# Projecting the first two blocks of a hybrid decoder layer together, with other loads and another end

### What is the reference?

```python
def layer(x, c, ...):
    mod = (jax.nn.silu(c) @ w_ada + b_ada)[:, None, :]
    sh1, sc1, g1, sh2, sc2, g2 = jnp.split(mod, N_MOD, axis=-1)
    h = rmsnorm(x, norm1_g) * (1 + sc1) + sh1
    m, gla_new, conv_new = mixer(h, gla_state, conv_state, ...)
    x = x + g1 * m
    h = rmsnorm(x, norm2_g) * (1 + sc2) + sh2
    f = jnp.square(jax.nn.relu(h @ w_up)) @ w_down
    return x + g2 * f, gla_new, conv_new
# mixer
    q, k, v, gz, r, bg, cg, hin = jnp.split(h @ w_in, idx, axis=-1)
    logd = log_sigmoid(gz @ w_gate_up + b_gate) / GATE_NORM
    o, gla_new = gla_recurrence(q * DK ** -0.5, k, v, logd, gla_state)
    o = rmsnorm(o, gla_norm_g) * silu(r)
    yc = bg * conv3(cg * hin)
    out = concat([o, yc]) @ w_out
```

### What was edited?

The steps 0 and 1 of each engine's stream become one hand-written sequence in which the projections of blocks 0 and 1 alternate, block 1 one group behind block 0. Block 1's squares and norm get a buffer of their own (where w_out goes later). The first block's output projection moves into step 2, and the later modulation parts come in threes in steps 2 and 3 and a pair in step 4. Two loads of constants join the load of the vectors, x of block 1 is loaded right behind that of block 0, and x of block 2 after the fourth group of w_in. In the last block's final norm the last square goes into the sum by a second matmul, ScalarE multiplies by final_g, and VectorE does four multiplies, each with a store of its own.

```diff
+MODS = {2: (4, 5, 6), 3: (7, 8, 9), 4: (10, 11)}
+        def xtp(i):
+            return WO0 if i == 1 else XT
 # TensorE
             mod(2, 6)
             mod(3, 7)
-            e.wait_ge(sem("s_c4"), 16)
-            for n in range(NB + 1):
+            nss(1, 3)
+            e.wait_ge(sem("s_c1"), 16)
+            gz(0)
+            vproj(0)
+            hproj(0, 0)
+            hproj(0, 1)
+            gate(0)
+            gz(1)
+            vproj(1)
+            cproj(0, 0)
+            cproj(0, 1)
+            hproj(1, 0)
+            hproj(1, 1)
+            rproj(0, 0)
+            rproj(0, 1)
+            cproj(1, 0)
+            cproj(1, 1)
+            kqproj(0, 0)
+            kqproj(0, 1)
+            kt_att(0)
+            gate(1)
+            rproj(1, 0)
+            rproj(1, 1)
+            kv(0)
+            bproj(0, 0)
+            bproj(0, 1)
+            e.wait_ge(sem("a_el"), 4)
+            nss(2, 4)
+            omm(0)
+            ss(0, 1)
+            kqproj(1, 0)
+            kqproj(1, 1)
+            bproj(1, 0)
+            bproj(1, 1)
+            for n in range(2, NB + 1):
...
+                    if n == 2:
+                        outp(0, 1)
                     bproj(n, 0)
...
+                    e.wait_ge(sem("q_addf"), 41)
                     e.wait_ge(sem("a_fl"), 5)
+                    e.matmul(pbs[7][:, 0:T], lhsT=ones_f, rhs=naccf[:, 0:T], start=True, stop=False)
+                    e.wait_ge(sem("a_sqf"), 48)
+                    e.matmul(pbs[7][:, 0:T], lhsT=ones_f, rhs=rl[1][:, 0:T], start=False, stop=True).then_inc(sem("p_fs"), 1)
 # ScalarE
             nsq(0)
+            nsq(1)
             nln(0, 0)
-            for n in range(NB + 1):
+            nln(1, 3)
+            gzc(0)
+            vc(0)
+            hc(0)
+            elc(0)
+            eqc(0)
+            gzc(1)
+            vc(1)
+            hc(1)
+            erc(0, 0)
+            erc(0, 1)
+            nsq(2)
+            kzc(0)
+            elc(1)
+            erc(1, 0)
+            eqc(1)
+            erc(1, 1)
+            nln(2, 4)
+            osq(0)
+            ors(0)
+            for n in range(2, NB + 1):
...
+                if b == 5:
+                    e.wait_ge(sem("a_sqf"), 8 * b + j + 1)
+                    e.activation(out=x, in_=x, func=AF.Copy, scale=vec[:, VF + j:VF + j + 1]).then_inc(sem("a_xg"), 1)
 # VectorE
-            gate_weights()
             modv(0, 4)
             modv(1, 5)
             modscale(0, VN1, 2)
             nm(0)
+            nm(1)
             modv(2, 6)
             modv(3, 7)
+            gate_weights()
             spread_wgz()
...
-            for kc in range(8):
-                yf(5, kc)
+            for q in range(4):
+                e.wait_ge(sem("a_xg"), 2 * q + 2)
+                x = x8[:, 2 * q:2 * q + 2, :]
+                e.tensor_tensor(out=x, in0=x, in1=V(naccf[:, 0:1], [[0, 2], [1, T]]), op=ALU.mult).then_inc(sem("d_y"), 1)
 # GpSimd
-            for q in (4, 5):
-                e.wait_ge(sem("p_mod"), q - 3)
-                ada(q)
+            e.wait_ge(sem("s_c1"), 16)
+            tree(0)
+            tree(1)
+            hadd(0)
+            hadd(1)
+            ada(4)
+            ada(5)
+            e.wait_ge(sem("q_h"), 4)
             e.dma_start(out=fl(WO0, 4096, BF16), in_=w_out[0]).then_inc(sem("s_wo"), 16)
             e.dma_start(out=fl(WO0 + 8192, 4096, BF16), in_=w_out[1]).then_inc(sem("s_wo"), 16)
+            ada(6)
...
 # SyncE
-                    e.wait_ge(sem("s_w%d" % (i + 2)), 16)
+                    e.wait_ge(sem("s_w%d" % (2 * i - 1)), 16)
...
             xload(0)
-            e.dma_start(out=scan_s, in_=scand).then_inc(sem("s_c2"), 16)
+            xload(1)
             e.dma_start(out=fl(ZA, 256), in_=w_gu).then_inc(sem("s_c3"), 16)
-            e.dma_start(out=ident, in_=cbd[:, 0:128]).then_inc(sem("s_c4"), 16)
-            e.dma_start(out=fl(NAF + 2560, 256, BF16), in_=cbd[:, 128:384]).then_inc(sem("s_c5"), 16)
-            xload(1)
             xload(2)
             xload(3)
+            e.dma_start(out=scan_s, in_=scand).then_inc(sem("s_c2"), 16)
```

More of the change, by code:

```diff
@@ L35, in nk, with VBK, RBK, QBK @@
     return BT[i] // 128
+def VBK(n):
+    return 6 if n == 1 else 0
+def RBK(n):
+    return 6 if n == 0 else 0 if n == 1 else 2
+def QBK(n):
+    return 2 if n == 0 else 0
 def CH(i):
@@ L304, in nss @@
                 e.wait_ge(sem("q_tree"), i + 1)
-                e.matmul(pbs[bank][:, 0:BT[i]], lhsT=ones_f, rhs=fl(XT, BT[i]), start=True, stop=True).then_inc(sem("p_nss"), 1)
+                e.matmul(pbs[bank][:, 0:BT[i]], lhsT=ones_f, rhs=fl(xtp(i), BT[i]), start=True, stop=True).then_inc(sem("p_nss"), 1)
             def gz(n):
@@ L320, in vproj @@
                 w_ready(n, 0)
+                if n == 1:
+                    e.wait_ge(sem("d_mod"), 4)
                 for k in range(nk(n)):
[L322 to L325, removed]
+                    if n >= 2 and k == 0:
+                        e.wait_ge(sem("d_q"), 2 * n)
+                    elif n >= 2:
+                        e.wait_ge(sem("d_k"), n)
                     for kc in range(8):
-                        ins = e.matmul(pbs[k][:, :], lhsT=hTb[n % 2][:, kc, k * 128:(k + 1) * 128], rhs=wv[:, kc, :], start=(kc == 0),
+                        ins = e.matmul(pbs[VBK(n) + k][:, :], lhsT=hTb[n % 2][:, kc, k * 128:(k + 1) * 128], rhs=wv[:, kc, :], start=(kc == 0),
                                        stop=(kc == 7))
@@ L334, in kt_att @@
                 e.wait_ge(sem("d_k"), m + 1)
-                wait_pos(e, "d_out", 4 * m)
+                if m == 0:
+                    e.wait_ge(sem("d_mod"), 4)
+                    e.wait_ge(sem("d_sr"), 2)
+                elif m == 1:
+                    e.wait_ge(sem("d_om"), 2)
+                else:
+                    e.wait_ge(sem("d_out"), 4 * m)
                 for k in range(nk(m)):
@@ L350, in hproj @@
                     w_ready(n, 1)
-                wait_pos(e, "d_yc", 2 * (n - 1) + half + 1 if n else 0)
+                if n >= 2:
+                    e.wait_ge(sem("d_yc"), 2 * (n - 1) + half + 1)
+                elif n == 1:
+                    e.wait_ge(sem("a_h"), half + 1)
+                elif half:
+                    e.wait_ge(sem("a_nln"), 2)
                 chunk2(n, wh, 2 * half, 2 + half).then_inc(sem("p_h"), 1)
@@ L381, in cproj @@
                     e.wait_ge(sem("a_v"), CH(n + 1))
+                if n == 1:
+                    e.wait_ge(sem("d_u"), half + 1)
                 chunk2(n, wc_, 2 * half, half).then_inc(sem("p_C"), 1)
@@ L410, in rproj @@
                     w_ready(n, 3)
-                e.wait_ge(sem("a_h"), 2 * n + half + 1)
-                chunk2(n, wr, 2 * half, 2 + half).then_inc(sem("p_r"), 1)
+                if n == 0:
+                    e.wait_ge(sem("a_v"), CH(1) + half + 1)
+                elif n == 1:
+                    e.wait_ge(sem("d_u"), 2 + half + 1)
+                else:
+                    e.wait_ge(sem("a_h"), 2 * n + half + 1)
+                chunk2(n, wr, 2 * half, RBK(n) + half).then_inc(sem("p_r"), 1)
             def ss(m, n):
@@ L436, in bproj @@
                     w_ready(n, 5)
-                e.wait_ge(sem("d_sr"), 2 * n + half + 1)
+                if n == 0 and half == 0:
+                    e.wait_ge(sem("d_q"), 2)
+                elif n == 0:
+                    e.wait_ge(sem("d_k"), 1)
+                elif n == 1:
+                    e.wait_ge(sem("d_yc"), half + 1)
+                else:
+                    e.wait_ge(sem("d_sr"), 2 * n + half + 1)
                 chunk2(n, wb, 2 * half, 2 + half).then_inc(sem("p_B"), 1)
@@ L725, in kmask, with gzc, vc @@
                              scale=vec[:, VSM + s:VSM + s + 1]).then_inc(sem("a_km"), 1)
+            def gzc(n):
+                T = BT[n]
+                e.wait_ge(sem("p_gz"), n + 1)
+                wait_pos(e, "p_gate", n)
+                e.activation(out=gzt[:, 0:T], in_=pbs[4][:, 0:T], func=AF.Copy).then_inc(sem("a_gz"), 1)
+            def vc(n):
+                for k in range(nk(n)):
+                    e.wait_ge(sem("p_v"), CH(n) + k + 1)
+                    if k == 0 and n >= 2:
+                        e.wait_ge(sem("p_o"), CH(n - 1))
+                    if k == 0 and n - 2 == IS:
+                        e.wait_ge(sem("p_kvs"), 16)
+                    e.activation(out=v_bf[n % 2][:, k, :], in_=pbs[VBK(n) + k][:, :], func=AF.Copy).then_inc(sem("a_v"), 1)
@@ new lines, in kzc @@
+            def kzc(m):
+                e.wait_ge(sem("p_kt"), m + 1)
+                wait_pos(e, "p_KV", PC(m))
+                if m == 0:
+                    e.wait_ge(sem("q_ms"), 1)
+                if m == IS + 1:
+                    e.wait_ge(sem("d_km"), 8)
+                kp = r4(pb5b[:, 0:256 * nk(m)], 2 * nk(m), 2)
+                for hh in range(2):
```

(131 more changed lines are left out.)

193 lines of the change are left out of this document (103 added, 90 removed).

### Where does the old version spend its time?

The page is one execution under the profiler, slowest core; times in us unless marked ns, Lnnn a source line. Parts: engine busy times, 40 slices in busy tenths (PEclk is TensorE's granted clock), DMA queues, the critical chain, the costliest instruction groups (busy, mean ns, idle before and its releaser), DMA issues.

```text
span 889.1 us, 16966 instructions; the slowest of 8 cores (872.9 to 889.1 us)
## 1 busy us (share of the span) xinstructions
PE 813.7 (92%) x6093; PEld 565.7 (64%) x6102; DVE 408.3 (46%) x863; ACT 315.9 (36%) x624; POOL 235.5 (26%) x254
## 2 busy tenths in 40 slices
PE   0267999999899999899999999999999999999995
PEld 0145888888677777656655656565656565665884
DVE  0324757658739573834323632353144515431622
ACT  1033534623635333533333442244135313521411
POOL 4422454443345443302231021112102120202001
PEclk9999999999988888889999999999999999999998
DMA  9999966283231404898892300030002001100101
GB/s 158 192 173 210 176 158 101 82 179 96 97 98 49 143 20 88 137 190 141 195 161 50 143 2 1 1 142 1 1 36 107 2 1 58 62 1 1 72 2 48
DMA packets 22594, 79.47 MB, mean 89 GB/s; under 512 B 2160, under 2 KB 13296, under 8 KB 15984
## 3 DMA queue, kind: packets, MB, share of 16 engines
q0 software_dynamic: 5328, 37.78, 26.1%
q1 hardware_dynamic: 17184, 40.60, 13.2%
HBM read 96.04 MB, written 20.12 MB: 131 GB/s over the span
## 4 chain that ended last, share of the span: by engine, by line
PE 79%; DMA 12%; issue 2%; POOL 2%; DVE 2%; ACT 2%; another core or an unknown queue 1%; DVEq 0%; POOLq 0%; ACTq 0%; SPq 0%
PE pb L528 24%; PE pb L546 22%; PE pb L286 16%; PE pb L463 7%; DMA mem<-w_in 5%; DMA mem<-w_down 4%; PE pb L327 3%; DMA x1d<-mem 2%; PE pb L426 2%; DMA mem<-x1d 1%; PE pb L316 1%; PE pb L299 1%; PE pb L556 1%; POOL mem L1256 0%
## 5 line engine op out<-in xcount | busy, mean ns | idle before, releaser
L528 PE MATMUL pb<-mem 128*128 128x384 bf16 (+1 forms) x1536 | 243.0, 320 | 0.0
L546 PE MATMUL pb<-mem 128*128 128x384 bf16 (+1 forms) x1536 | 237.6, 317 | 1.6 <-DMA mem<-w_down 1.6
L528 PEld LDWEIGHTS pb<-mem 128*128 128x128 bf16 x1536 | 151.5, 99 | 90.4 <-issue 2.5
L546 PEld LDWEIGHTS pb<-mem 128*128 128x128 bf16 x1536 | 150.1, 98 | 88.2 <-issue 2.9
L286 PE MATMUL pb<-mem 128*128 128x256 bf16 (+1 forms) x1440 | 168.0, 279 | 12.0 <-DMA mem<-w_in 10.8
L286 PEld LDWEIGHTS pb<-mem 128*128 128x128 bf16 x1440 | 139.4, 102 | 39.0 <-issue 19.4
L1120 DVE SCALAR_TENSOR_TENSOR mem<-pb,mem 128x384 bf16<-128x384 f32 (+1 forms) x192 | 102.2, 535 | 127.1 <-ACT mem L703 127.1
L703 ACT ACTIVATE mem<-pb 128x384 f32<-128x384 f32 (+1 forms) x192 | 90.1, 472 | 138.9 <-PE pb L528 90.9
L1132 DVE SCALAR_TENSOR_TENSOR mem<-pb,mem 128x384 f32<-128x384 f32 (+1 forms) x40 | 23.6, 591 | 145.2 <-PE pb L546 145.2
L710 ACT ACTIVATE mem<-mem 128x384 f32<-128x384 f32 (+1 forms) x48 | 24.2, 504 | 176.4 <-DVE mem L1132 142.4
L1346 POOL TENSOR_TENSOR mem<-mem 128x384 f32<-128x384 f32 (+1 forms) x36 | 34.3, 952 | 143.5 <-ACT mem L710 143.5
(11 more groups left out here) (130 smaller groups left out, 703.1 us busy)
## 6 DMA issues: line engine op xcount, KB each, us to landing
mem<-w_ada POOLq DMA_DIRECT2D x12, 1024.0 KB, 17.0
mem<-xpT SPq DMA_DIRECT2D x8, 1024.0 KB, 10.6
mem<-w_up POOLq DMA_DIRECT2D x8, 1024.0 KB, 13.9
mem<-w_down POOLq DMA_DIRECT2D x8, 1024.0 KB, 23.8
mem<-x1d SPq DMA_DIRECT2D x5, 1536.0 KB, 7.0
yT<-mem SPq DMA_DIRECT2D x10, 768.0 KB, 3.5
mem<-w_in POOLq DMA_DIRECT2D x6, 1024.0 KB, 56.6
x1d<-mem SPq DMA_DIRECT2D x10, 512.0 KB, 4.4
```

The source lines that it names most:

```text
L528: ins = e.matmul(pbs[f % 4][:, 0:T], lhsT=w[:, kc, :], rhs=h2T[b % 2][:, kc, 0:T], start=(kc == 0), stop=(kc == 7))
L546: ins = e.matmul(pbs[4 + g % 3][:, 0:T], lhsT=w[:, k, :], rhs=aT[:, k, 0:T], start=(k == 0), stop=(k == 31))
```

### How long did it take before?

| what | us |
|---|---|
| median of 3 runs | 881.04 (880.5 to 881.13) |
| the profiled execution, its own time | 890.69 |
| its span, slowest core (core 6) | 889.1 (others 872.9 to 886.3) |
| TensorE busy over the span | 813.7 (92%) |
| TensorE busy from 45 to 80 us | 22.0 |
| share of DMA busy from 20 to 120 us | 0.94 to 1.05 |
| last matmul to the end of the span | 7.6 |

### What was expected?

TensorE was taken as busy without a gap from 84 us, with DMA setting the pace in the head. 881.0 - 7.3 (head) + 2.5 (denser chains, w_ada) - 1.8 (end) = 874.4 us; predicted 874.5, range 869.5 to 880.

### Did it help?

About level: a run takes 0.36% more time than it did.

The change made the kernel slower: 885.72 us against 881.96 us, ratio 1.0036 with a 95% interval of 1.0021 to 1.0051. Timed again on another chip (885.5 us before, 888.6 us after) the ratio was 1.0034 (1.0021 to 1.0047). So the loss is 0.36%, some 3.2 us: small, but clear of the noise. It was forecast at 874.5 us.

A forecast was written before the change was run, and what follows sets the result against it.

The forecast's parts named there:

- the filled waits net of a later start: Head: block 1's landed groups fill 13.0 us of TensorE waits, the start slips 5.7 us, leaving 7.3 us.
- the end: Kernel's end: GpSimd's last add leaves the chain, eight multiplies become four, last store is smaller; 1.8 us gained.
- denser chains: Chains over ScalarE, VectorE and GpSimd, plus w_ada's third part due by about 115 us: 2.5 us lost.
- I estimate that L316 begins at 49 us, 5.7 us later: Head: first projection, at 43.26 us before, slips behind block 1's norm on VectorE and its squares on ScalarE.
- The first output only moves to step 2: After step 1: block 0's output projection changes place only; no cost of its own was given.
- The waits for w_in, 13.0 us: Head, 43 to 84 us: TensorE waits 10.8 us (L286) and 2.2 us (L327), to be filled by block 1.
- the way to the other side that the prediction named: Head: block 1's x near 45 us holds block 0's norm, TensorE begins at 57 us, time 884 us; slower 0.10.
- busy without a gap from 84 us on: From 84 us on: TensorE has no gaps, so the change can pay only at the kernel's two ends.

### Why was the prediction wrong?

The change was forecast as a gain of 6.6 us (7.3 from the filled waits net of a later start, 1.8 at the end, 2.5 lost to denser chains) and it cost 3.2 us, 0.36%.

**The main cause is the late start of the first projection**, which ate the whole gain of projecting two blocks together. On the same core it began 13.6 us later than before (55.85 us against 42.24), and the pairing gave back 14.5 us up to step 2. With VectorE's order alone mended, so that the gate weights, the modulation and w_gz come ahead of block 1's norm, the first projection began at 46.6 us and the kernel was some 9 us faster than the changed one (ratio 0.9932 with the kernel before, 0.9914 to 0.9950).

**The step that failed: "I estimate that L316 begins at 49 us, 5.7 us later"** (L316 is the first projection). It began at 56.4 us on the core of that estimate, 7.4 us later still. The estimate counted block 1's norm and the sum behind w_ada's fourth part, and left out that the diff also moves the seven operations of the gate weights behind that norm. Before, they ran at 31 to 34.5 us, in VectorE's idle time. Now they ran at 46.6 to 55.8 us, and four of them took 1.8 to 2.0 us instead of 0.3 to 0.4, while GpSimd was adding the shift. With the gate weights moved back between the norms alone, the four took 0.29 to 0.43 us and the start came 4.8 us earlier, at 51.6 us. The other 2.6 us are mostly the fourth part of w_ada, for whose delay the estimate had no term: it was used at 39.9 us instead of 37.5.

The GPSIMD Engine Reference of the Trainium skill, section Specifications, says that GpSimd's interfaces to SBUF are shared with VectorE, with contention for VectorE operations in a 2-port mode or with two SBUF inputs. By that rule the two slowed subtractions, which have two SBUF inputs, meet GpSimd's additions, and the trace agrees: they took 2.02 and 1.94 us. The other two slowed ones are a cast and a multiply by a scalar, with one SBUF tensor as input; whether they ran in a 2-port mode no run here shows. The last two of the seven, which ran behind GpSimd's last addition, took 0.47 and 0.48 us.

**"The first output only moves to step 2" was wrong too.** With the output and the pairs of w_ada put back in step 1 the kernel was 4.2 us faster than the changed one (ratio 0.9987, 0.9977 to 0.9997), and steps 2 and 3 fell back to 34.9 us each. The place of x of block 4 is that of block 0's result. So the output frees it, a store of 1 MB has to land first (11 us, beside three loads of w_ada), then the load takes 8 us, and ScalarE's in-order stream holds the copies of v and k behind it: on core 3 8.2 us of waiting there and 4.6 us on TensorE, on the eight cores 1.1 to 4.6 us on TensorE. The two gains don't add. With VectorE's order and the output both put right, the kernel was only 6.2 us faster than the changed one (ratio 0.9965, 0.9949 to 0.9980), and in its trace TensorE, started earlier, waits 7.2 us for a part of w_ada in step 1 and then runs slowly for nine us. So the late output was a loss beside the late start, and none beside the early one.

The forecast had 2.5 us for "denser chains, and the third part of w_ada". Steps 2 and 3 lost 5.9 us on average over the cores, for other reasons; TensorE never waited for the third part. The DMA: Bandwidth & Descriptors page of the Trainium skill, section Queues, rings and completion order, says that each DMA engine takes turns between the queues that have work. The trace agrees that store and loads hinder each other: before, the store of block 0 was issued from 117.7 us, 13 us behind two parts of w_ada, and x of block 4 went out 6.4 us later; now the store is issued from 143.5 us, 13 us behind three parts, and x goes out 13.6 us later. How much of that is the third part wasn't tried alone.

**What held, and what was luck.** The waits for w_in, 13.0 us, did go away, and not only because the start was late: with the first projection at 46.6 us they were 0.6 us. The pairing gave back 14.5 us, close to the 13.0 forecast, but in part by a term that the forecast didn't have: behind such waits two groups of 32 matmuls took 5.32 and 6.44 us instead of 3.65, so 4.5 us were slow matmuls, and new waits of 3.5 us for other engines came in on the other side. x of block 1 came at 26.6 us (31 was estimated), so the way to the other side that the prediction named, x holding back block 0's norm, didn't happen; the start slipped by nearly the same 14 us from VectorE's order, and that its 884 us lies near the measured time is luck. TensorE was not quite "busy without a gap from 84 us on": from 160 to 350 us it was busy for 178 of 190 us before the change, in stretches that the change doesn't touch. The end was forecast at 1.8 us and is 2.2 us (8.35 against 10.5 us from the last residual to the end).

**The sum.** On core 3, up to step 8: -0.9 us at step 2 (13.6 lost, 14.5 won), +3.1 in step 2, +6.1 in step 3, -1.7 in the unchanged steps 4 to 7, in all +6.6 us. Then -3.7 us from there to the last residual, where nothing was changed either, and -2.2 us at the end: +0.7 us for this pair of profiles, where the runs say +3.2. The 5.4 us won in unchanged stretches are not explained. Part of them may be no more than this one profile of the kernel before, which was slow: its cores 0 to 5 reach 883.6 us, where the median run took 881.96. The granted clock goes the same way (its mean, side by side on one chip, was 0.992 for the changed kernel and 0.985 for the one before), but most of that difference on core 3 lies ahead of step 2, not in the unchanged stretches. Why it is higher with the change beyond step 2 stays open.

Also open is how the 4.2 us divide between the late output and the parts of w_ada in threes. Moving block 4's squares and tree sum back within step 3 was meant to price a part of it and made the kernel 6.0 us slower instead, as TensorE then waited 5.1 us for that sum.

### What carries over to other kernels?

When a diff rewrites the order of an in-order engine, list every operation that now stands ahead of the one on the path, small set-up work too, and ask what runs on GpSimd beside it: set-up of 3.3 us put the start off by 4.8 us here. Work that is interleaved to fill waits pays only if the first unit starts as early as it did alone, so the second unit's operations go behind everything that the first still needs. Before an output is moved later, follow its buffer: store, reload, and the first in-order instruction that waits for the reload. And try two mends together as well as apart: 9 us and 4 us made 6 us here.

### What did the runs show of the hardware?

A wait of TensorE can go on costing after it ends. In the run with x of block 4 moved, TensorE stood idle for 5.1 us, and the windows of its trace show the granted clock at 0.50, the 1.2 GHz level, for 182 to 187 us. (Columns: stretch, its length, busy us and count of PE, PEld, DVE, ACT and POOL, granted clock, DMA share, GB/s.)

```profile
182.00:184.00 2.00, 2.00 (x4) 1.23 (x5) 0.00 (x0) 0.83 (x3) 0.72 (x2) 0.50 0.00 0
184.00:187.00 3.00, 3.00 (x7) 1.09 (x6) 2.84 (x8) 2.72 (x6) 0.00 (x0) 0.50 1.05 167
```

Four f32 matmuls took 3.62 us there against 1.98 us in the changed kernel at the same place. With VectorE's order and the output both put right, the 7.2 us wait for w_ada was followed by a clock of 0.50 from 98 to 107 us, and the same four took 3.75 us.

It doesn't follow every time. In step 8, which the change doesn't touch, the same 32 matmuls stand behind the same wait of 2.07 us for ScalarE, first in the kernel before, then in the changed one (core 3, 325 to 400 us):

```profile
342.73 5.32 PE L286 MATMUL pb<-mem 128*128 128x256 bf16 x32 [2.07 <-ACT mem L778]
```

```profile
349.31 3.65 PE L302 MATMUL pb<-mem 128*128 128x256 bf16 x32 [2.07 <-ACT mem L860]
```

Two more costs that no list of waits shows: VectorE operations of 0.3 to 0.4 us became 1.8 to 2.0 us beside GpSimd additions of 1.9 us each, about one per addition, and eight multiplies of 3.25 us took 5.76 us beside GpSimd's tree sum.
